# A state-space layer on one core: the eight groups of tap loads issued by GpSimd instead of SyncE

## The chip, the cores and the metric

The kernel runs on 1 core of one Trainium2 chip. The metric is the device time of one execution in microseconds (us); the median of several runs is compared. All data are 32-bit floats.

## What is computed

Two blocks of a model run one after the other on 256 positions (and 256 of context): first an attention layer with low-rank keys (MLA) and a state-space layer (S5), then a block with two kinds of attention and a gated convolution. The change lies in the S5 layer. Cut to what matters:

```python
def _s5_direction(u_ctx, u_lat, lam, dt, bmat, cmat):
    lam_bar = jnp.exp(lam * dt[:, None])
    b_bar = ((lam_bar - 1.0) / lam)[..., None] * bmat
...
    def step(h, u_chunk):
        bu = jnp.einsum('btgs,gps->btgp', u_chunk.astype(jnp.complex64), b_bar)
        a = jnp.broadcast_to(lam_bar, bu.shape)
        _, xs = lax.associative_scan(_ssm_combine, (a, bu), axis=1)
        xs = xs + powers[None] * h[:, None]
        y = jnp.einsum('btgp,gsp->btgs', xs, cmat).real
        return xs[:, -1], y
...
u_l, g_l = jnp.split(h_lat @ w_in, 2, axis=-1)
for direction in range(2):
...
    y_l = y_l + yl
y = jax.nn.gelu(y)
ya, yb = jnp.split(y @ w_glu + b_glu, 2, axis=-1)
return ((ya * jax.nn.sigmoid(yb)) * jax.nn.silu(g)) @ w_out
```

There are 128 groups of 16 channels with 64 complex states each, and the sum runs over both directions in time.

## The kernel before

**How the S5 layer is tiled.** Time is cut into blocks of L = 8 steps. Within a block the output is a product of the inputs with a small table of taps (the direct influence of one step on another); over the blocks it comes from the states, which a recurrence on VectorE carries. The 128 groups are worked on in NB = 4 quarters q of 32, each in two halves hq, and a quarter has 8 units u (numbered 8q to 8q + 7). The tables are made earlier, during the attention layer, and stored to DRAM: `mb` (inputs to states) and `mc` (states to outputs), 512 KB for each of the 32 units, and the taps (`k_scratch`). The layer's inputs u go through DRAM too, to change their layout.

**What TensorE does** (its program begins at L416). After the input projection (`s5_tile`, L709) come, per quarter, `additions(q)` (L722: inputs times `mb`, into the states) and `outputs(q)` (L737). `outputs` waits for `states(q)` from VectorE and then, for each half, waits for the taps (`t_in`, L741), multiplies u by them (signal `yt_mm`) and adds four units, each behind a wait for its `mc` block (signal `yc_mm`). The order is outputs(0) after 13 of the 16 u tiles, outputs(1) after the 16th, outputs(2) after the gates' tiles, and outputs(3) right after outputs(2) and one set of transposes.

**The buffers.** There is one tile for the taps, `tt_sb` (L269, 128 partitions by 16 by 128), so the taps of a half can be loaded only when the half before has been multiplied. `mc_in` and `mb_in` hold three units each, so block u can be loaded when unit u - 3 is done. The weights have a ring of three slots of 2 MB.

**The queues.** SyncE issues every load of the kernel, in the order that is written out by hand at L2145 to L2219, and it waits before each for the buffer to be free; ScalarE issues the stores to DRAM (taps: L1118). All that stands behind a waiting load on SyncE waits too. A group of taps (`t_load`, L2130) is eight loads of 128 KB, one for each j of the 8 steps, each to 16 partitions in rows of 128 floats. It waits for the taps' stores (`k_out`), then for the tile:

```python
for kp in (4 * q + 2 * hq, 4 * q + 2 * hq + 1):
    sp.wait_ge(*S.at("k_out%d" % (kp % 2), kp))
if q or hq:
    sp.wait_ge(*S.at("yt_mm", (q, 0) if hq else (q - 1, 1)))
else:
    sp.wait_ge(*S.at("x1", 3))
```

Further helpers on SyncE's queue are `mc_load` (L2123), `mb_load` (L2116), `u_load` (L2105: 16 loads of 64 KB) and `ring_load` (L2064: weights). GpSimd has no program of its own here.

Of the kernel before, what the change touches and what calls it, by code (L numbers as in the profile page):

```python
# [20 lines left out]
P = 128  # L21
# [16 lines left out]
GS, NG, NP = 16, 128, 64  # L38
L = 8
NC = 2 * T // L  # L40
NCL = T // L
NB = 4
# [91 lines left out]
def dview(ap, offset, *steps):  # L134
    return bass.AP(tensor=ap.tensor, offset=ap.offset + offset, ap=[list(s) for s in steps])


def build(nc, a, out, counts, places):
    with ExitStack() as stack:
        S = Signals(nc, stack, counts)  # L140
        block = stack.enter_context(nc.Block())
# [3 lines left out]
        k_dram = nc.dram_tensor("k_scratch", [NU // 2, P, 15 * GS], F32).ap()  # L145
# [123 lines left out]
        tt_sb = take(16, P)  # L269
# [1789 lines left out]
                    tt(x[:, t, cols], at_bank("down", n, t), x[:, t, cols], ALU.add).then_inc(*S.up("res3", (n, t)))  # L2059


        @block.sync
        def _(sp):
            def ring_load(i):  # L2064
                src, shape, freed, parts = loads[i]
                if i >= SLOTS:
                    sp.wait_ge(*S.at(*loads[i - SLOTS][2]))
                o = slot(i, *shape)
                if parts is None:
                    sp.dma_start(o, src).then_inc(*S.up(f"slot{i % SLOTS}", i, by=16))  # L2070
                else:
                    for n, part in enumerate(parts):
                        sp.dma_start(o[:, n], part).then_inc(*S.up(f"slot{i % SLOTS}", i, by=16))
# [31 lines left out]
            def u_load(q):  # L2105
                for i in (4 * q + 2, 4 * q + 3):
                    sp.wait_ge(*S.at("u_out%d" % (i % 2), i))
                if q >= 2:
                    sp.wait_ge(*S.at("yc_mm", 8 * (q - 2) + 7))
                for j in range(L):  # L2110
                    for par in range(2):
                        src = dview(u_dram, (par * 64 + 16 * q) * GS * 2 * T + j * NC, (2 * T, GS), (GS * 2 * T, 16), (1, NC))
                        o = u_sb[16 * j:16 * j + 16, q % 2, par * 16 * NC:(par + 1) * 16 * NC].rearrange("p (g c) -> p g c", g=16)
                        sp.dma_start(o, src).then_inc(*S.up("u_load%d" % (q % 2), q, by=16))  # L2114

            def mb_load(u0, u1):  # L2116
                for u in range(u0, u1):
                    if u >= 3:
                        sp.wait_ge(*S.at("st_mm", u - 3))
                    sp.wait_ge(*S.at("mbt_out%d" % (u % 2), u))  # L2120
                    sp.dma_start(mb_in[:, u % 3, :], mb_dram[u]).then_inc(*S.up("mb_in%d" % (u % 3), u, by=16))

            def mc_load(u0, u1):  # L2123
                for u in range(u0, u1):
                    if u >= 3:
                        sp.wait_ge(*S.at("yc_mm", u - 3))
                    sp.wait_ge(*S.at("mc_out%d" % (u % 3), u))
                    sp.dma_start(mc_in[:, u % 3, :].rearrange("p (a n) -> p a n", a=8), mc_dram[u]).then_inc(*S.up("mc_in%d" % (u % 3), u, by=16))

            def t_load(q, hq):  # L2130

                for kp in (4 * q + 2 * hq, 4 * q + 2 * hq + 1):
                    sp.wait_ge(*S.at("k_out%d" % (kp % 2), kp))
                if q or hq:
                    sp.wait_ge(*S.at("yt_mm", (q, 0) if hq else (q - 1, 1)))
                else:
                    sp.wait_ge(*S.at("x1", 3))
                for j in range(L):
                    src = dview(k_dram, (4 * q + 2 * hq) * P * 240 + (7 - j) * GS, (240, GS), (16 * 240, 16), (1, P))
                    sp.dma_start(tt_sb[16 * j:16 * j + 16, :, :], src).then_inc(*S.up("t_in", (q, hq), by=16))  # L2140

            def ring(key):
                ring_load(load_no[key])

# [39 lines left out]
            mb_load(0, 3)  # L2184
            mc_load(0, 3)
            ring(("s5in", 1))
            t_load(0, 0)
            u_load(0)
            ring(("s5in", 3))
            mb_load(3, 11)  # L2190
            u_load(1)
            ring(("s5in", 5))
            mb_load(11, 19)
            t_load(0, 1)
            mc_load(3, 8)
            t_load(1, 0)
            mc_load(8, 11)
            ring(("s5in", 6))
            u_load(2)
            mb_load(19, 27)  # L2200
            ring(("s5in", 7))
            t_load(1, 1)
            mc_load(11, 16)
            t_load(2, 0)
            mc_load(16, 19)
            u_load(3)
            for i in range(first_glu, first_glu + 1):
# [1 line left out]
            mb_load(27, 32)  # L2209
            for i in range(first_glu + 1, first_glu + 3):  # L2210
                ring_load(i)
            t_load(2, 1)
            mc_load(19, 24)
            t_load(3, 0)
            mc_load(24, 27)
            t_load(3, 1)
            mc_load(27, 32)
            for i in range(first_glu + 3, len(loads)):
                ring_load(i)  # L2219
# [54 lines left out]
```

## Time and profile before

| | |
|---|---|
| median of 3 runs | 1917.85 us (1917.71 to 1918.23) |
| the profiled execution | 1918.97 us, of which the span from the first to the last instruction is 1917.2 us |
| TensorE busy | 1636.9 us (85%) |
| VectorE, ScalarE, GpSimd busy | 737.8, 358.0 and 0.2 us |
| loads from `k_scratch` (taps) | 64 of 128 KB, median 6.2 us from issue to landing |
| loads from `mc_scratch`, `mb_scratch` | 32 each of 512 KB, median 7.1 and 4.7 us |
| loads from `u_scratch` | 64 of 64 KB, median 2.9 us |

The page counts busy time of each engine over the whole span. TensorE's share is that of its instructions, and its waits lie in single places, so the places are read from timelines: one row is a run of instructions of one line, with its start, its length, the number of instructions, and in brackets how long the engine stood idle before it and what ended the wait. SyncE's rows (SPq) are issues of transfers, not the transfers. "To landing" is the time from an issue to the moment its data have arrived. The 16 DMA engines' busy share is the sum of the transfers' times over 16 engines; it can exceed 1, as transfers overlap within an engine.

### The profile page before, as it was taken

How to read it: one execution, taken by the hardware profiler on the slowest of the kernel's cores; microseconds unless marked ns; L12 is line 12 of the kernel's file. 1: busy time of each engine (PE TensorE's matmuls, PEld its weight loads, DVE VectorE, ACT ScalarE, POOL GpSimd, SP SyncE). 2: the span in 40 equal slices, each digit the busy share in tenths (PEclk: the TensorE clock that was granted, in tenths of full speed). 3: DMA queues.
4: the chain of work that ended last, by engine and by line, in shares of the span. 5: the costliest groups of instructions: out<-in, count | busy, mean ns of one | idle time of the engine just before them, and what ended most of it. 6: DMA issues, size and time to landing. Idle time of an engine off the chain costs nothing.

```text
span 1917.2 us, 22257 instructions
## 1 busy us (share of the span) xinstructions
PE 1636.9 (85%) x9036; PEld 1069.1 (56%) x9036; DVE 737.8 (38%) x1540; ACT 358.0 (19%) x834; POOL 0.2 (0%) x4
## 2 busy tenths in 40 slices
PE   2999859979989875887668499999979998899999
PEld 1555535545555444454457488888434554488854
DVE  3889714434458977077065100011130111123310
ACT  0222222222211222121212110000021344121100
POOL 0000000000000000000000000000000000000000
PEclk8999879989999987998879799999989999989999
DMA  8545630030096564455794933534434221434442
GB/s 248 198 138 191 197 143 1 2 120 1 1 261 227 158 231 126 138 179 153 213 203 144 222 120 132 174 133 169 160 118 159 104 88 45 158 105 156 152 139 81
DMA packets 228839, 272.57 MB, mean 142 GB/s; under 512 B 66608, under 2 KB 143746, under 8 KB 228482
## 3 DMA queue, kind: packets, MB, share of 16 engines
q1 hardware_dynamic: 180912, 222.19, 37.0%
q10 hardware_dynamic: 47825, 48.95, 7.4%
q8 instruction: 73, 1.20, 0.3%
q14 instruction: 29, 0.23, 0.0%
HBM read 230.35 MB, written 40.76 MB: 141 GB/s over the span
## 4 chain that ended last, share of the span: by engine, by line
PE 76%; DVE 7%; DMA 6%; SPq 4%; ACT 4%; issue 3%; ACTq 1%; DVEq 0%
PE bank L419 72%; PE bank L422 3%; DMA memory<-mb_scratch 2%; DMA memory<-mc_scratch 2%; ACT memory L1185 1%; SPq L2140 1%; SPq L2092 1%; DMA mc_scratch<-memory 1%; SPq L2114 1%; DVE memory L1768 1%; DVE memory L1780 1%; SPq L2079 1%; DVE memory L1787 1%; DMA memory<-in_w_mod 0%; SPq L2070 0%
## 5 line engine op out<-in xcount | busy, mean ns | idle before, releaser
L419 PE MATMUL bank<-memory 128*128 128x256 f32 (+8 forms) x8272 | 1537.0, 389 | 155.0 <-DMA memory<-mc_scratch 51.7
L419 PEld LDWEIGHTS bank<-memory 128*128 128x128 f32 (+4 forms) x8272 | 975.6, 170 | 672.3 <-issue 454.2
L422 PE MATMUL bank<-memory 128*128 128x128 f32 (+1 forms) x764 | 115.1, 294 | 121.3 <-DVE memory L1848 20.4
L422 PEld LDWEIGHTS bank<-memory 128*128 128x128 f32 (+1 forms) x764 | 94.4, 151 | 171.1 <-issue 115.0
L1891 DVE TENSOR_TENSOR memory<-memory 128x256 f32<-128x256 f32 x56 | 23.3, 416 | 156.6 <-ACT memory L1264 156.6
L2045 DVE SCALAR_TENSOR_TENSOR memory<-bank,memory 128x255 f32<-128x255 f32 x44 | 21.0, 478 | 113.6 <-ACT memory L1416 113.6
L1938 DVE TENSOR_SCALAR memory<-bank,memory 128x256 f32<-128x256 f32 x16 | 6.6, 478 | 148.4 <-PE bank L419 148.4
L1768 DVE TENSOR_REDUCE memory<-bank 128x1 f32<-128x512 f32 (+1 forms) x48 | 33.1, 691 | 56.9 <-PE bank L419 55.5
L1106 ACT ACTIVATE memory<-bank 128x512 f32<-128x512 f32 x64 | 34.8, 595 | 105.8 <-PE bank L422 104.4
L1185 ACT ACTIVATE memory<-bank,memory 128x512 f32<-128x512 f32 (+1 forms) x64 | 36.2, 578 | 90.6 <-DVE memory L1771 90.6
L1945 DVE TENSOR_TENSOR memory<-memory 128x256 f32<-128x256 f32 x16 | 6.7, 420 | 105.8 <-ACT memory L1316 105.8
L1316 ACT ACTIVATE memory<-bank,memory 128x256 f32<-128x256 f32 x16 | 6.3, 474 | 214.2 <-PE bank L419 214.2
L1416 ACT ACTIVATE memory<-bank,memory 128x256 f32<-128x256 f32 x44 | 22.4, 560 | 125.9 <-PE bank L419 125.9
L1262 ACT ACTIVATE memory<-bank 128x128 f32<-128x128 f32 x64 | 26.5, 414 | 52.8 <-PE bank L419 52.6
L1660 DVE TENSOR_TENSOR memory<-memory 128x512 f32<-128x512 f32 x32 | 22.1, 691 | 24.8 <-PE bank L422 24.0
L1795 DVE TENSOR_TENSOR memory<-bank,memory 128x512 f32<-128x512 f32 x16 | 11.1, 692 | 49.2 <-PE bank L419 49.2
L1991 DVE TENSOR_REDUCE memory<-bank 128x1 f32<-128x128 f32 x8 | 2.3, 291 | 71.5 <-PE bank L419 71.5
L2059 DVE TENSOR_TENSOR memory<-bank,memory 128x512 f32<-128x512 f32 x4 | 2.8, 692 | 69.8 <-PE bank L419 69.8
L1244 ACT ACTIVATE memory<-bank 128x512 f32<-128x512 f32 x16 | 9.6, 597 | 103.5 <-PE bank L419 103.5
L1275 ACT ACTIVATE memory<-bank 64x512 f32<-64x512 f32 x16 | 9.5, 591 | 96.8 <-PE bank L419 96.6
L1264 ACT ACTIVATE memory<-bank 128x128 f32<-128x128 f32 x64 | 27.4, 428 | 0.0
L1831 DVE TENSOR_TENSOR memory<-bank,memory 128x512 f32<-128x512 f32 x12 | 8.2, 684 | 49.4 <-PE bank L419 40.9
(224 smaller groups left out, 885.5 us busy)
## 6 DMA issues: line engine op xcount, KB each, us to landing
memory<-in_s_w_glu SPq DMA_DIRECT2D x16, 2048.0 KB, 8.8
memory<-in_w_mod SPq DMA_DIRECT2D x12, 2048.0 KB, 12.9
memory<-in_w_ffn_up SPq DMA_DIRECT2D x22, 1024.0 KB, 6.3
memory<-in_w_in SPq DMA_DIRECT2D x10, 2048.0 KB, 7.7
mb_scratch<-memory ACTq DMA_DIRECT2D x32, 512.0 KB, 2.9
mc_scratch<-memory ACTq DMA_DIRECT2D x32, 512.0 KB, 4.2
memory<-in_s_w_in SPq DMA_DIRECT2D x8, 2048.0 KB, 11.0
memory<-mb_scratch SPq DMA_DIRECT2D x32, 512.0 KB, 4.7
```

The lines of the kernel that those rows point to most:

```text
L419: return nc.tensor.matmul(o, l, r, start=start, stop=stop, skip_group_check=free)
L422: return nc.tensor.transpose(o, i, ident[0:n, 0:n])
L1106: A(mbt_(u)[:, dr * 512:(dr + 1) * 512], at_bank("mbT", u, dr), ACT.Copy).then_inc(*S.up("mbt", (u, dr)))
L1185: A(o, i, ACT.Exp, bias=st0[:, 24 + 4 * (h % 2) + t:25 + 4 * (h % 2) + t], scale=MLA_SCALE, accum_out=st0[:, 32 + 4 * (h % 2) + t:33 + 4 * ...
L1262: A(over(xs_ctx[:, n:n + 1], (32, 2), (8, 2), (64, NCL)), over(b[:, 256 * dr + 31 * dr:256 * dr + 31 * dr + 1], (P, 2), (64, 2), (1 - 2 * ...
L1264: ins = A(over(xs_lat[:, q % 2, 64 + n:65 + n], (32, 2), (8, 2), (64, NCL)), over(b[:, 256 * dr + 32 + 31 * dr:256 * dr + 33 + 31 * dr], ( ...
L1416: A(cg[:, n, half, :], at_bank("up", f, half)[:, i * T:(i + 1) * T], ACT.Identity, scale=column("conv_w2", fb), bias=column("conv_b", fb)) ...
L1660: tt(o[0], w[0], b[0], ALU.mult).then_inc(*S.up("unit_op", (u, 0)))
L1768: ins = V.tensor_reduce(st0[:, 48 + c + t:49 + c + t + (t == 2)], i, AX, ALU.max)
L1780: ts(o, o, st0[:, 56 + c + t:57 + c + t], None, ALU.mult).then_inc(*S.up("pn", (h, t)))
L1891: tt(tmp(2 * n), at_(v, c + 64 * (i - 1)), r1, ALU.mult).then_inc(*S.up("step", (q, i, 2 * n)))
L2045: link(stt(o[:, 1:T], b[:, 0:T - 1], column("conv_w1", fb), o[:, 1:T], ALU.mult, ALU.add))
```

## The change

`t_load` moves, unchanged in its waits and its transfers, from SyncE to a program of its own on GpSimd, which calls it for all eight groups in order. SyncE's calls of it are removed; the order of what stays there is the same.

```diff
+        @block.gpsimd
+        def _(pool):
+
+            def t_load(q, hq):
+
+                for kp in (4 * q + 2 * hq, 4 * q + 2 * hq + 1):
+                    pool.wait_ge(*S.at("k_out%d" % (kp % 2), kp))
+                if q or hq:
+                    pool.wait_ge(*S.at("yt_mm", (q, 0) if hq else (q - 1, 1)))
+                else:
+                    pool.wait_ge(*S.at("x1", 3))
+                for j in range(L):
+                    src = dview(k_dram, (4 * q + 2 * hq) * P * 240 + (7 - j) * GS, (240, GS), (16 * 240, 16), (1, P))
+                    pool.dma_start(tt_sb[16 * j:16 * j + 16, :, :], src).then_inc(*S.up("t_in", (q, hq), by=16))
+
+            for q in range(NB):
+                for hq in range(2):
+                    t_load(q, hq)
...
             ring(("s5in", 1))
-            t_load(0, 0)
             u_load(0)
...
             mb_load(11, 19)
-            t_load(0, 1)
             mc_load(3, 8)
-            t_load(1, 0)
             mc_load(8, 11)
             ring(("s5in", 6))
             u_load(2)
             mb_load(19, 27)
             ring(("s5in", 7))
-            t_load(1, 1)
             mc_load(11, 16)
-            t_load(2, 0)
             mc_load(16, 19)
             u_load(3)
...
-            t_load(2, 1)
             mc_load(19, 24)
-            t_load(3, 0)
             mc_load(24, 27)
-            t_load(3, 1)
             mc_load(27, 32)
```

On SyncE, at outputs(0), the queue before reads as follows, from the `mb` blocks of quarter 1 to the u loads of quarter 2 (L2121 is `mb_load`, L2140 the taps (0,1) and (1,0), L2128 `mc_load`, L2070 a weight, L2114 `u_load`):

```order
L2121 DMA memory<-mb_scratch 128x1024 x8
L2140 DMA memory<-k_scratch 16x16x128 x8
L2128 DMA memory<-mc_scratch 128x1024 x5
L2140 DMA memory<-k_scratch 16x16x128 x8
L2128 DMA memory<-mc_scratch 128x1024 x3
L2070 DMA memory<-in_s_w_in 128x8x512
L2114 DMA memory<-u_scratch 16x16x64 x16
```

And now, in the same place (lines are 19 further down in this part of the file up to `mc_load`, and the 8 `mc` blocks are those two groups of 5 and 3):

```order
L2140 DMA memory<-mb_scratch 128x1024 x8
L2147 DMA memory<-mc_scratch 128x1024 x8
L2089 DMA memory<-in_s_w_in 128x8x512
L2133 DMA memory<-u_scratch 16x16x64 x16
L2140 DMA memory<-mb_scratch 128x1024 x8
```

Both groups of taps are gone from the queue, and the `mc` blocks follow the `mb` blocks directly.

On GpSimd, whose whole order before is the start-up (one ISA instruction and four memsets), stands now:

```order
L2267 ISA
L2267 MEMSET const-float32-0.0 128x1
L2267 MEMSET const-float32-1.0 128x1
L2267 MEMSET const-bfloat16-1.0 128x1
L2267 MEMSET const-uint8-127 128x1
L2062 UNCONDITIONAL_BRANCH
L2075 DMA memory<-k_scratch 16x16x128 x64
L139 UNCONDITIONAL_BRANCH
```

All 64 tap loads stand there, with nothing between them. The orders of TensorE, VectorE and ScalarE are the same as before.

## Rows read from the trace of the kernel before

**Rows 1.** The page: busy us, share of the span, instructions of each engine.

```profile
PE 1636.9 (85%) x9036; PEld 1069.1 (56%) x9036; DVE 737.8 (38%) x1540; ACT 358.0 (19%) x834; POOL 0.2 (0%) x4
```

**Rows 2.** Timeline of SyncE's issues: start us, length us, engine, line, transfer, count.

```profile
889.79 4.28 SPq L2140 DMA_DIRECT2D memory<-k_scratch  x8
...
906.52 5.08 SPq L2140 DMA_DIRECT2D memory<-k_scratch  x8
911.70 1.36 SPq L2128 DMA_DIRECT2D memory<-mc_scratch  x3
...
961.74 10.28 SPq L2140 DMA_DIRECT2D memory<-k_scratch  x8
...
1058.77 7.40 SPq L2140 DMA_DIRECT2D memory<-k_scratch  x8
...
1090.60 4.77 SPq L2140 DMA_DIRECT2D memory<-k_scratch  x8
```

**Rows 3.** All tap issues (ns, minimum/median/maximum; first and last start) and landings.

```profile
L2140 SPq DMA_DIRECT2D memory<-k_scratch x64: 318/449/3329, 755.3 to 1094.9; - x64
...
DMA to landing us min/median/max: 2.8/6.2/10.3
```

**Rows 4.** Timeline of TensorE: start us, length us, instructions [idle before <- what ended it].

```profile
900.37 7.58 PE L419 MATMUL bank<-memory 64*32 64x128 f32 x160 [7.92 <-DMA memory<-mc_scratch]
911.13 15.04 PE L419 MATMUL bank<-memory 64*32 64x128 f32 x64 [3.18 <-DMA memory<-mc_scratch]
936.36 4.83 PE L419 MATMUL bank<-memory 128*64 128x64 f32 x96 [10.19 <-DMA memory<-u_scratch]
...
979.53 7.26 PE L419 MATMUL bank<-memory 64*32 64x128 f32 x160 [15.13 <-DMA memory<-mc_scratch]
...
1072.56 6.84 PE L419 MATMUL bank<-memory 64*32 64x128 f32 x160 [11.12 <-DMA memory<-mc_scratch]
1081.87 1.11 PE L419 MATMUL bank<-memory 64*32 64x128 f32 x32 [2.48 <-DMA memory<-mc_scratch]
...
1088.56 6.41 PE L419 MATMUL bank<-memory 128*32 128x128 f32 x128 [2.16 <-issue]
1101.79 7.57 PE L419 MATMUL bank<-memory 64*32 64x128 f32 x160 [6.83 <-DMA memory<-mc_scratch]
```

**Rows 5.** Windows: stretch, its us, busy us of five engines, clock, DMA share, GB/s.

```profile
889.80:901.30 11.50, 3.58 (x116) 3.24 (x113) 10.83 (x22) 0.00 (x0) 0.00 (x0) 0.77 1.04 227
961.70:980.50 18.80, 3.67 (x116) 3.33 (x117) 18.25 (x55) 0.00 (x0) 0.00 (x0) 0.66 1.08 262
1058.80:1073.50 14.70, 3.58 (x116) 3.24 (x112) 4.83 (x9) 1.15 (x5) 0.00 (x0) 0.77 1.09 292
```

**Rows 6.** Landings of the eight taps (0,1), first issued at 889.8, last at 893.6.

```profile
DMA to landing us min/median/max: 3.1/4.3/5.6
```

**Rows 7.** ScalarE's sixteen stores to the taps' scratch: issue times in ns.

```profile
L1118 ACTq DMA_DIRECT2D k_scratch<-memory x16: 325/1518/3475, 117.5 to 712.7; - x16
```

**Rows 8.** SyncE's timeline: the mc load released by unit 20, ahead of taps (3,0).

```profile
1077.72 0.32 SPq L2128 DMA_DIRECT2D memory<-mc_scratch  x1
```

**Rows 9.** Landing of the 2 MB weight load issued at 919.3.

```profile
DMA to landing us min/median/max: 11.3/11.3/11.3
```

**Rows 10.** Landings of two such weight loads, issued at 802.0 and 847.8.

```profile
DMA to landing us min/median/max: 9.2/9.4/9.7
```

**Rows 11.** Landing of the mc load issued at 906.1, taps (1,0) behind it.

```profile
DMA to landing us min/median/max: 5.0/5.0/5.0
```

**Rows 12.** Landing of the last mc load, issued at 1107.5.

```profile
DMA to landing us min/median/max: 3.5/3.5/3.5
```

**Rows 13.** The three mc loads behind taps (3,1): issues and landings.

```profile
L2128 SPq DMA_DIRECT2D memory<-mc_scratch x3: 376/382/393, 1095.5 to 1096.4; - x3
...
DMA to landing us min/median/max: 6.3/7.0/7.7
```

**Rows 14.** VectorE's copies from SBUF to SBUF between 889.8 and 905 us.

```profile
L1921 DVE COPY memory<-memory x4: 293/293/293, 893.7 to 903.4; 128x256 f32<-128x256 f32 x4
```

More of the change, by code:

```diff
@@ L2128, in mc_load @@
                     sp.dma_start(mc_in[:, u % 3, :].rearrange("p (a n) -> p a n", a=8), mc_dram[u]).then_inc(*S.up("mc_in%d" % (u % 3), u, by=16))
[L2130 to L2140, printed above, removed]
             def ring(key):
```

## Prediction

> **What bounds the kernel now.** I read the page's busy line first: TensorE works 1636.9 us of the 1917.2 us span, and GpSimd does four memsets, 0.2 us in all [rows 1]. So the queue that the loads go to is empty, and what the change is worth is decided where TensorE stands still near a tap load. The timeline of SyncE's issues gives the places [rows 2]: eight groups of eight tap loads, of which one, (0,0), is issued at 755.3 [rows 3], 130 us before its use, and seven between 889 and 1100 us. The timeline of TensorE then shows which of them it feels [rows 4]. In each half of an output stage TensorE multiplies by the taps, adds three units whose mc blocks lie ready, waits for the fourth block, multiplies by it, and needs the next taps. The waits for that fourth block are 7.92, 15.13, 11.12 and 6.83 us in stages 0 to 3, and at 1088.56 it stands 2.16 us; that row names no releaser, but what can be late there is taps (3,0), released some 12 us before. One unit takes 1.1 us (the row at 1081.87). A tap load is issued when the previous taps are used up, since there is one tile for them; the mc load behind it was free to go about 1 us later, but SyncE was still issuing taps.
>
> Last I read the table of windows over three such stretches [rows 5]: the 16 DMA engines are busy 1.04, 1.08 and 1.09 of the time (above 1 because transfers overlap in an engine). So TensorE waits there for transfers, and SyncE's issue time is only a part of it: the eight taps of (0,1) are issued within 4.28 us [rows 2], but the first lands 3.1 us after its issue and the last 5.6 us after its own [rows 6], so 889.8 + 3.1 = 892.9 and 893.6 + 5.6 = 899.2: 0.9 us per tap load of 128 KB.
>
> **The change, part by part.** It removes 64 issues from SyncE and adds 64 on GpSimd, with the same waits and the same bytes. GpSimd can start each group when its tile is free; nothing else is queued there except the next group. What the change costs or brings is how late the last tap lands.
>
> Let p be GpSimd's time for one issue. The shortest way from an issue to its landing here is 2.8 us [rows 3], of which 0.3 us is the issue, so the last tap lands X = 8p + 2.5 us after its tile is free. No row shows a DMA on GpSimd. Bounds for p: SyncE issues the same load in 0.45 us (median), 3.33 us at the longest [rows 3]. Between them I take 1.5 us, from the nearest row by an engine other than SyncE on the same scratch: ScalarE's stores to it, 1.518 us in the median [rows 7]. That is a choice, as ScalarE's rows hold stalls too. So X = 14.5 us.
>
> Now the time that each group had, from the tile's release (first issue, [rows 2]) to its use (end of the wait plus 1.1 us, [rows 4]):
> - (0,1): 900.37 + 1.1 - 889.79 = 11.7 us; 14.5 makes TensorE wait 2.8 us longer.
> - (1,1): 979.53 + 1.1 - 961.74 = 18.9 us; there is room.
> - (2,1): 1072.56 + 1.1 - 1058.77 = 14.9 us; room, barely.
> - (3,0): the release is one unit before SyncE's mc issue at 1077.72 [rows 8], about 1076.6; use at 1088.56, so 12.0 us: 2.5 us longer.
> - (3,1): 1101.79 + 1.1 - 1090.60 = 12.3 us: 2.2 us longer.
> - (1,0) has some 50 us, from 906.52 to shortly before 961.74, (2,0) more, (0,0) 130 us: nothing up to p = 5.
>
> For (1,1) and (2,1) I book no gain: their stretches are filled with transfers (1.08 and 1.09, [rows 5]), a 2 MB weight load among them, and the bytes are the same. Taps: 2.8 + 2.5 + 2.2 = +7.5 us.
>
> Two gains stand against it. First, SyncE no longer stands before taps (1,0) for 5.08 us before three mc loads at 911.70 [rows 2]; these landed in the way of the weight load after them, which took 11.3 us [rows 9] where two others took 9.2 and 9.7 [rows 10]. TensorE waits 10.19 us for the u loads behind it, until 936.36 [rows 4]. Of the 1.9 us difference I take 1.5. Second, the last mc block of a first stage half landed 5.0 us after its issue with taps right behind it [rows 11], 3.5 us without (the last of all, [rows 12]), and TensorE waits 3.18 us for it at 911.13 [rows 4]. The taps now start before it, but at a slower pace: 0.5 us each at two such places, 1.0 us. The sum is +7.5 - 1.5 - 1.0 = +5.0 us, on the profiled execution 1918.97 + 5.0 = 1924.0. The median of the runs, 1917.85, is 1.1 us below that execution, so I forecast 1923 us.
>
> A rule that speaks against any gain here is in the Trainium skill, "DMA: Bandwidth & Descriptors", section "Issuing engines are not separate DMA queues": loads from all issuing engines share the same 16 DMA engines, so a second issuer saves its sequencer's time only. The shares near 1.1 [rows 5] agree, and by this rule alone the sum would be that of rival 2 below. The same page's section "Latency and other measured facts" puts the first byte from GpSimd at about 1 us; with that as p, an estimate, X would be 10.5 us and the sum -1.2 - 1.5 - 1.8 - 2.5 = -7.0 us.
>
> **Rivals.**
> 1. *Faster: SyncE's issue time was the wait.* GpSimd issues in 0.9 us or less, and the fourth mc block passes the taps. The last tap then lands 3.1 + 7 x 0.9 = 9.4 us after release, plus 1.2 us for the one mc load that must also come through (three of them, issued from 1095.5 to 1096.4, land 6.3 to 7.7 us later, [rows 13]: 1.15 us apart). 10.6 us against 11.7, 12.0 and 12.3 is -1.1 - 1.4 - 1.7 = -4.2, with the gains -6.7 us: 1911. It decides below p of about 1.0. For it: SyncE's 0.45 us. Against: the busy DMA engines.
> 2. *No change: the transfers decide.* An issue of up to 1.2 us, but all three mc blocks pass ahead of the last taps: 9.4 + 3 x 1.2 = 13.0 us, so +1.3 + 1.0 + 0.7 = +3.0, less 2.5: 1918. For it: the shares of [rows 5].
> 3. *Much slower: GpSimd's issue becomes the bound.* At p = 2.5, X = 22.5: 10.8 + 3.6 + 7.6 + 10.5 + 10.2 = +42.7 us, and the gains go, as taps (1,0) then run into the u loads: 1961. At 3.33, X = 29.1: 17.4 + 10.2 + 14.2 + 17.1 + 16.8 = +75.7 us: 1994. It decides above p = 2.0. Against it: only SyncE's longest issues are that long, and those stand behind a 2 MB load.
> 4. *VectorE holds GpSimd up.* VectorE works 10.83 of 11.5 us and 18.25 of 18.8 us beside groups (0,1) and (1,1) [rows 5]. If GpSimd's issue stood still for all of it, (0,1) would be late by 2.8 + 10.8 and (1,1) by 14.5 + 18.2 - 18.9 = 13.8 us: +30 us with the rest, 1948. If only VectorE's copies held it, 4 x 0.29 us near (0,1) [rows 14], 1924. The Trainium skill, "SBUF — State Buffer", section "SBUF: two separate sides", says that VectorE's two-port copies lock GpSimd out of writing descriptors. By that rule it is the small version; no row here shows GpSimd and VectorE together.
>
> That GpSimd does not take the loads over can be left out: its order of instructions holds all 64.
>
> **How the numbers follow.** What a measurement of this kernel can tell from no change is about 0.2%, 3.8 us. The forecast's own case is p from 1.2 (X = 12.1, +0.5 us for the taps, 1916) to 2.0 (X = 18.5, 6.8 + 3.6 + 6.5 + 6.2 = +23.1, less some 1.5 of gains: 1939), chance 0.42. Rival 1 has 0.20, rival 2 0.12, rival 3 0.22, rival 4 0.04. Faster by over 0.2% is rival 1: 0.20. Within: rival 2 and the forecast up to p of 1.45, 0.13 of its 0.42: 0.25. Slower: the rest of the forecast, rivals 3 and 4: 0.55. The likeliest case's own range is 1916 to 1939; for 8 in 10 it runs from 1910, under rival 1, to 1962, which leaves out half of rival 3.
>
> **What would show it.** GpSimd's issue rows give p at once, and the span from the first issue of a group to its last landing gives X. If the forecast holds, TensorE waits for taps (its releaser a k_scratch load) ahead of the second half of stages 0 and 3 and for (3,0), the waits for the fourth mc block shrink to 2 or 3 us, those of stages 1 and 2 change little in sum, and the u wait at 936 shrinks by 1 to 2 us. It is wrong if p lies below 1.2 or above 2.0, if taps land much later than X with p as measured, or if the time moves in another stretch than 885 to 1115 us.

## The result, and the profile after

The changed kernel takes 1929.06 us (median of 5 runs, 1924.99 to 1933.4) beside 1917.85 us of the kernel before (median of 5 runs, 1911.67 to 1922.93). The ratio is 1.0061, with a 95% interval of 1.0033 to 1.0089: slower, by about 11 us. The forecast was 1923 us with a range of 1910 to 1962. The profiled execution of the changed kernel, 1924.99 us, is the shortest of its five, so its end understates the loss: 10.6 us are lost where the taps are loaded (the table below), and 4.6 of them come back behind that stretch, in work that the change does not touch. No cause was sought for these 4.6 us.

**GpSimd's own part** comes first, since the prediction's sum began with it: the line of all 64 tap issues (ns, minimum/median/maximum, first and last start), and their landings.

```profile
L2075 POOL DMA_DIRECT2D memory<-k_scratch x64: 562/562/675, 750.0 to 1108.5; - x64
...
DMA to landing us min/median/max: 3.2/7.0/12.3
```

GpSimd takes 0.56 us for an issue, nearly as little as SyncE's 0.45 [rows 3], and almost always the same. The timeline of GpSimd (start us, length us, count, and in brackets the idle time before) shows the groups:

```profile
888.31 4.43 POOL L2075 DMA_DIRECT2D memory<-k_scratch  x8 [133.75 <-PE bank L419]
...
1081.37 4.43 POOL L2075 DMA_DIRECT2D memory<-k_scratch  x8 [15.29 <-PE bank L419]
1097.96 2.22 POOL L2075 DMA_DIRECT2D memory<-k_scratch  x4 [12.15 <-PE bank L419]
1106.80 2.23 POOL L2075 DMA_DIRECT2D memory<-k_scratch  x4 [6.61 <-issue]
```

A group is out after 4.43 us. On the critical chain (start us, us, what) its first issue comes 0.57 us after the end of the multiplication that frees the tile:

```profile
887.74 0.02 issue
...
888.31 3.87 POOL memory L2075 x7
```

In the kernel before, the same multiplication ended at 889.71 and SyncE's first issue came at 889.79 [rows 2]. GpSimd's last group alone is cut in two by a pause of 6.61 us, to which the second and the eleventh experiment come back.

**TensorE's timeline** shows what became of the waits [rows 4]:

```profile
893.81 1.20 PE L419 MATMUL bank<-memory 64*32 64x128 f32 x32 [3.33 <-DMA memory<-mc_scratch]
904.56 5.60 PE L419 MATMUL bank<-memory 128*32 128x128 f32 x128 [9.54 <-DMA memory<-k_scratch]
914.19 16.69 PE L419 MATMUL bank<-memory 64*32 64x128 f32 x64 [4.03 <-DMA memory<-mc_scratch]
940.70 5.36 PE L419 MATMUL bank<-memory 128*64 128x64 f32 x96 [9.82 <-DMA memory<-u_scratch]
...
981.57 7.29 PE L419 MATMUL bank<-memory 64*32 64x128 f32 x160 [15.34 <-DMA memory<-mc_scratch]
992.66 21.46 PE L419 MATMUL bank<-memory 64*32 64x128 f32 x208 [3.80 <-DMA memory<-mc_scratch]
...
1076.96 7.38 PE L419 MATMUL bank<-memory 64*32 64x128 f32 x160 [13.15 <-DMA memory<-mc_scratch]
1088.40 1.23 PE L419 MATMUL bank<-memory 64*32 64x128 f32 x32 [4.07 <-DMA memory<-mc_scratch]
...
1095.42 5.74 PE L419 MATMUL bank<-memory 128*32 128x128 f32 x128 [2.39 <-issue]
1105.33 1.10 PE L419 MATMUL bank<-memory 64*32 64x128 f32 x32 [4.16 <-DMA memory<-mc_scratch]
1114.43 6.46 PE L419 MATMUL bank<-memory 128*32 128x128 f32 x128 [8.00 <-DMA memory<-k_scratch]
...
1125.14 5.13 PE L419 MATMUL bank<-memory 128*128 128x256 f32 x23
```

Two rows of the kernel before, from the same view, complete those of [rows 4]: the last mc block of stage 1, and the start of the next stage (the layer's output gate, recognized by its 128x256 form).

```profile
990.14 21.49 PE L419 MATMUL bank<-memory 64*32 64x128 f32 x208 [3.35 <-DMA memory<-mc_scratch]
...
1114.52 10.74 PE L419 MATMUL bank<-memory 128*128 128x256 f32 x49
```

What was one wait for a fourth mc block, 7.92 us at 900.37, is now two: 3.33 us for that block and 9.54 us for taps. From the release of the tile for (0,1) (889.71 before, 887.74 now) to the wait's end for the last mc block of stages 0, 1 and 2 (stage q is `outputs(q)`) and to the start of the gate, the stretches are:

| from, to | before | after | difference |
|---|---|---|---|
| release (0,1), last mc block of stage 0 | 911.13 - 889.71 = 21.4 | 914.19 - 887.74 = 26.4 | +5.0 |
| to the last mc block of stage 1 | 79.0 | 78.5 | -0.5 |
| to the last mc block of stage 2 | 91.7 | 95.7 | +4.0 |
| to the start of the gate | 32.7 | 36.7 | +4.1 |

That is 12.6 us, all of it between 885 and 1125 us. The release itself came 2.0 us earlier, so the gate starts 10.6 us later than before; the medians differ by 11.2. It is idle time, not slower work. The windows from 885 us to the gate, of the kernel before and of the changed one, in the columns of [rows 5]:

```profile
885.00:1114.50 229.50, 147.74 (x2089) 117.08 (x2088) 84.89 (x220) 39.25 (x112) 0.00 (x0) 0.82 0.74 189
...
885.00:1125.00 240.00, 145.57 (x2083) 115.75 (x2083) 82.93 (x214) 39.17 (x112) 31.05 (x56) 0.81 0.69 181
```

TensorE is busy for 145.57 us where it was for 147.74, at a mean clock of 0.81 for 0.82, and stands idle for 12.7 us more.

**Why the taps are late** stands in the table of transfers over the stretch from the first issue of (0,1) to its last landing, 888.3 to 904.6 (queue: packets, MB, share of 16 engines; then issues, KB each, median us to landing):

```profile
DMA packets 1086, 3.39 MB, mean 208 GB/s; under 512 B 208, under 2 KB 208, under 8 KB 1084
...
q1 hardware_dynamic: 576, 2.10, 54.0%
q0 software_dynamic: 384, 1.05, 35.0%
...
memory<-mc_scratch SPq DMA_DIRECT2D x4, 512.0 KB, 8.9
memory<-k_scratch POOLq DMA_DIRECT2D x8, 128.0 KB, 8.8
```

and before, from the first issue of the group to the end of the unit behind TensorE's wait, 889.8 to 901.4:

```profile
DMA packets 2677, 2.65 MB, mean 229 GB/s; under 512 B 176, under 2 KB 2224, under 8 KB 2675
...
memory<-mc_scratch SPq DMA_DIRECT2D x3, 512.0 KB, 7.1
memory<-k_scratch SPq DMA_DIRECT2D x8, 128.0 KB, 4.3
```

Before, the taps' 1.05 MB went first and the mc blocks after them, in the order in which TensorE needs them; the last tap landed some 9.5 us after the release (893.6 + 5.6 [rows 6]). Now it lands 16.8 us after it, for four mc blocks, 2.10 MB, run beside the taps: SyncE, freed of the taps, issues each block as soon as its buffer is free, the first lands earlier, TensorE gets on, frees the next buffer, and a fourth block is issued too. The blocks land at 893.8, 897.8, 903.0 and 904.9. TensorE has two blocks that it cannot use yet, the third is about to land, and it waits for taps. The Trainium skill, "DMA: Bandwidth & Descriptors", section "Queues, rings and completion order", says that each DMA engine takes turns between the queues that have work, packet by packet. The trace agrees as far as it goes: both queues moved in the same 16.3 us, at 54.0 and 35.0% of the engines, and three blocks landed between the first tap (891.8) and the last (904.5).

### The profile page after: what moved, and what is told of

Read it like the earlier page. It is cut to its first block, busy times and chain, and to the rows that moved or that the text cites. A ratio compares the mean times of both kernels' runs of the same rounds, so it can differ in the third digit from the quotient of the medians.

```text
span 1923.2 us, 22257 instructions
## 1 busy us (share of the span) xinstructions
PE 1630.8 (85%) x9036; PEld 1065.6 (55%) x9036; DVE 737.8 (38%) x1540; ACT 358.3 (19%) x834; POOL 35.8 (2%) x68
## 4 chain that ended last, share of the span: by engine, by line
PE 75%; DMA 8%; DVE 6%; ACT 4%; issue 3%; SPq 3%; POOL 0%; ACTq 0%; DVEq 0%; POOLq 0%
PE bank L419 72%; PE bank L422 3%; DMA memory<-mc_scratch 3%; DMA memory<-mb_scratch 2%; ACT memory L1185 1%; DMA memory<-k_scratch 1%; SPq L2111 1%; DMA mc_scratch<-memory 1%; SPq L2133 1%; DVE memory L1768 1%; DVE memory L1780 1%; SPq L2098 1%; DVE memory L1787 1%; DMA memory<-in_w_mod 0%; POOL memory L2075 0%
## 5 line engine op out<-in xcount | busy, mean ns | idle before, releaser
L2075 POOL DMA_DIRECT2D memory<-k_scratch x64 | 35.6, 564 | 1073.0 <-DVE memory L1848 749.6
L1795 DVE TENSOR_TENSOR memory<-bank,memory 128x512 f32<-128x512 f32 x16 | 11.1, 692 | 49.0 <-PE bank L419 49.0
L2059 DVE TENSOR_TENSOR memory<-bank,memory 128x512 f32<-128x512 f32 x4 | 2.8, 692 | 69.8 <-PE bank L419 69.8
```

Of the source, the lines that this page charges most:

```text
L2075: pool.dma_start(tt_sb[16 * j:16 * j + 16, :, :], src).then_inc(*S.up("t_in", (q, hq), by=16))
```

## The experiments

T is the theory that the loss is the order: two queues share the DMA engines, where one queue had put every transfer in the order of need. Its rivals are named with each run. The times are medians, the ratios those to the kernel before on the same chip, and the last column is the start of the gate in each profiled execution, against 1114.52 before. That start is from one execution each, and two executions can differ by some us where their kernels do not: runs 8 and 9 leave the u wait ahead of stage 1 at 936.94 and 933.04, and no edit between them lies ahead of it. mc7 and mc23 are the mc blocks of units 7 and 23, the last of stages 0 and 2.

| run | us | ratio, 95% interval | gate, us |
|---|---|---|---|
| change | 1929.06 | 1.0061, 1.0033 to 1.0089 | +10.6 |
| mc blocks held back | 1929.19 | 1.0067, 1.0048 to 1.0086 | +12.1 |
| first group on SyncE | 1927.09 | 1.0062, 1.0045 to 1.0080 | +8.4 |
| no GpSimd, mc first | 1921.74 | 1.0032, 1.0015 to 1.0050 | +13.1 |
| held, and first group on SyncE | 1923.63 | 1.0045, 1.0027 to 1.0063 | +6.4 |
| taps held too | 1918.97 | 1.0026, 1.0010 to 1.0041 | +2.6 |
| second halves alone | 1922.51 | 1.0043, 1.0028 to 1.0057 | +6.8 |
| first halves alone | 1920.73 | 1.0026, 1.0014 to 1.0038 | +3.3 |
| before, weights moved | 1900.89 | 0.9928, 0.9906 to 0.9951 | -13.7 |
| and a second tile | 1895.60 | 0.9885, 0.9870 to 0.9900 | -24.7 |
| that, with the change | 1907.16 | 0.9948, 0.9935 to 0.9960 | -10.0 |
| second tile, third weight moved | 1886.59 | 0.9851, 0.9827 to 0.9875 | -32.4 |

The profiled execution of the fourth row was the longest of its ten (1932.09 us), so its gate start overstates its loss.

**1. The mc blocks held back.** The changed kernel; SyncE waits for the urgent taps before the later mc blocks.

```diff
-            mc_load(3, 8)
+            mc_load(3, 4)
+            sp.wait_ge(*S.at("t_in", (0, 1)))
+            mc_load(4, 8)
...
+            sp.wait_ge(*S.at("t_in", (3, 0)))
```

(The same for (1,1), (2,1) and (3,1).)

> The changed kernel, with SyncE waiting for the taps to land (t_in) before it issues the second and third mc block of stages' second halves, and before the first three of stage 3; the first (awaited) mc block still goes at once. Theory T (transfers: mc blocks that SyncE issued behind the taps now share the DMA engines with them and make the taps land late): last tap of (0,1) lands 11 to 12 us after its tile is free instead of 16.8, (2,1) and (3,0) earlier by 2 us each, total 8 to 12 us below the changed kernel, so 0.995 to 1.002 of the kernel before. Rival R (GpSimd's queue itself is slow, whatever else is in flight): taps land as late as in the changed kernel, the mc blocks later still, ratio 1.006 or more.

TensorE's timeline of this run:

```profile
900.03 1.93 PE L419 MATMUL bank<-memory 128*32 128x128 f32 x32 [4.12 <-DMA memory<-k_scratch]
903.61 3.64 PE L419 MATMUL bank<-memory 64*32 64x128 f32 x64 [1.64 <-DMA memory<-mc_scratch]
909.10 1.94 PE L419 MATMUL bank<-memory 64*32 64x128 f32 x32 [1.85 <-DMA memory<-mc_scratch]
917.66 17.64 PE L419 MATMUL bank<-memory 64*32 64x128 f32 x64 [6.62 <-DMA memory<-mc_scratch]
```

The taps of (0,1) land 11.2 us after their release, as T said and R did not; but the time is the 1.006 or more that R forecast. The blocks that were held are now late themselves (1.64, 1.85), and mc7, the last of the stage, is waited for 6.62 us where it was 3.18 [rows 4]: GpSimd issues the taps of (1,0), which have 50 us to spare, the moment their tile is free (902.58), and they share with the one block that TensorE wants (issued at 905.6, landed 12.0 us later). T had looked at one half of the order only.

**2. The first group on SyncE.** The changed kernel with (0,0) back in SyncE's queue, so that GpSimd has 56 loads (SyncE's group counts its landings on a semaphore of its own).

```diff
-                    t_load(q, hq)
+                    if q or hq:
+                        t_load(q, hq)
...
+            t_load(0, 0)
```

> The changed kernel, with group (0,0) alone issued by SyncE again, so that GpSimd issues 56 loads, not 64. Theory S (GpSimd can issue about 60 such loads and then has to let the earlier ones land first): no group is split any more, the 6.6 us pause inside (3,1) is gone, its last tap lands 14 to 16.8 us after release instead of 17.0, gain 0 to 3 us. Rival (the pause comes from the transfers in flight there): (3,1) is split again after 4 loads, with a pause of 5 us or more.

GpSimd's last group is whole again:

```profile
1095.31 4.43 POOL L2075 DMA_DIRECT2D memory<-k_scratch  x8 [12.21 <-PE bank L419]
```

So the pause goes when the loads are fewer. But TensorE still waits 10.21 us for the taps of (3,1), until 1111.72, 17 us after their release: without the pause four mc blocks, 2.10 MB, fill the time beside them. Neither the pause nor where (0,0) stands decides the loss.

**3. No GpSimd, three mc blocks ahead of the taps.** The kernel before, with the order of its one queue changed so that the mc blocks run ahead of the taps as they do in the changed kernel.

```diff
+            mc_load(3, 6)
             t_load(0, 1)
-            mc_load(3, 8)
+            mc_load(6, 8)
```

(The same in the other stages.)

> The kernel before, all loads on SyncE, with the three mc blocks of the second halves put ahead of the taps in the queue, in all four stages; GpSimd issues nothing. Theory T (who comes first in the DMA engines decides): TensorE's wait moves from the fourth mc block to the taps, which land 13.5 to 16 us after release at (0,1) and (3,1), ratio 1.002 to 1.006. Rival R (the loss comes from GpSimd as the issuer): within 0.2% of the kernel before.

```profile
894.51 1.11 PE L419 MATMUL bank<-memory 64*32 64x128 f32 x32 [1.73 <-DMA memory<-mc_scratch]
906.53 6.70 PE L419 MATMUL bank<-memory 128*32 128x128 f32 x128 [10.91 <-DMA memory<-k_scratch]
```

The picture of the changed kernel's TensorE, a short wait for mc and a long one for taps, without one load on GpSimd. Its ratio, 1.0032, lies in T's range and is half of the loss: an order with mc blocks ahead of the taps costs without a second issuer (the interval's lower end, 1.0015, still lies within R's 0.2%). It is not the changed kernel's order exactly. In one queue the taps also stand behind SyncE's wait for the buffers of all three blocks, and the first is issued only at 893.26; GpSimd issued it at 888.31.

**4. Both edits of 1 and 2.**

> The first two edits together: (0,0) on SyncE, and the later mc blocks held until the taps have landed. Theory T with S: taps of (0,1), (3,0) and (3,1) land 10.5 to 12 us after release, the pause is gone, ratio 0.993 to 1.000. Rival R: 1.005 or more.

The time, 1.0045, lies between the two forecasts, and its interval reaches into R's but not into T's. TensorE still waits 5.00 us for mc7 (at 916.52) and 3.41 for mc23 (1088.28), each issued beside taps of the next stage: the half that the first run had shown.

**5. The taps held too.** Run 4, and GpSimd waits before (1,0), (2,0) and (3,0) for the mc block that TensorE wants.

```diff
                     pool.wait_ge(*S.at("yt_mm", (q, 0) if hq else (q - 1, 1)))
+                    if not hq:
+                        pool.wait_ge(*S.at("mc_in%d" % ((8 * q - 1) % 3), 8 * q - 1))
```

> Kernel: the run before last (SyncE holds back the later mc blocks until the urgent taps have landed; the first group of taps is SyncE's) and, new, GpSimd issues the groups (1,0), (2,0) and (3,0) only once the mc block that TensorE waits for at that moment (7, 15, 23) has landed. Theory T (the loss is the order in the DMA engines that two queues share; GpSimd's issue costs nearly nothing): the waits for mc7 and mc23 fall from 5.00 and 3.41 us to 3.2 and 2.6 or less, mc7 lands within 5 us of its issue, and with the order of the kernel before restored the ratio to it is 0.998 to 1.003. Rival R (a tap load that GpSimd issues is dearer by itself: its start after the release, 0.56 us per issue, its landing): the ratio stays at 1.004 or more although the mc waits fall.

```profile
903.06 5.26 PE L419 MATMUL bank<-memory 64*32 64x128 f32 x96 [1.49 <-DMA memory<-mc_scratch]
908.59 15.03 PE L419 MATMUL bank<-memory 64*32 64x128 f32 x64 [0.28 <-DMA memory<-mc_scratch]
...
1087.41 1.93 PE L419 MATMUL bank<-memory 128*32 128x128 f32 x32 [5.77 <-issue]
```

The wait for mc7 is nearly gone and the one for mc23 is 1.76, as T said, and the ratio falls to 1.0026, inside T's range, where R wanted 1.004 or more (the interval ends just there). It does not reach 1. An order over two queues can be had only by waiting for a landing, and each such wait adds a transfer's way (an mc block issued at 899.61, when the taps had landed, lands 3.4 us later); (3,0), held for mc23, is now late itself (5.77 us; the row names no releaser). These waits need not be all of the last 0.26%. At (0,1) the taps and the one block issued with them were through 11.3 us after the release here, 1.86 MB at 166 GB/s, and 10.6 us after it in the kernel before, where part of two more blocks came in the same time, 2.24 MB at 211 GB/s. So something of R is left beside the order, 0.5 us of it the later first issue (0.57 us after the release for 0.08). How the 0.26% is divided was not separated.

**6 and 7. One part of the change alone.** GpSimd issues only the four second halves (q,1), or only the four first halves (q,0); the rest stand on SyncE where they stood.

```diff
-                for hq in range(2):
-                    t_load(q, hq)
+                t_load(q, 1)
...
+            t_load(1, 0)
             mc_load(8, 11)
```

> Kernel: of the changed kernel only the four second-half groups (q,1) are issued by GpSimd; the first-half groups (q,0) stand in SyncE's queue where they stood before. T: the taps of (0,1), (2,1) and (3,1) still land 2 to 5 us later than before, since three mc blocks are issued beside them, and the waits for mc7 and mc23 are those of the kernel before (3.2 and 2.5 us); ratio 1.002 to 1.005. R (a cost per load on GpSimd, whatever its place): half of the loss, as in the run with the other half, 1.003 in both.

> Kernel: of the changed kernel only the four first-half groups (q,0) are issued by GpSimd; the second-half groups (q,1) stand in SyncE's queue where they stood before. T: TensorE waits for the fourth mc block of each stage as before (7.9, 15.1, 11.1, 6.8 us) and for no taps there; the waits for mc7 and mc23 are 1 to 2 us longer than before, since the taps of the next stage pass them; ratio 1.001 to 1.003, less than the run with the second halves. R (a cost per load): the same ratio in both, 1.003.

TensorE's wait at the second half of stage 0, second halves on GpSimd:

```profile
903.91 5.34 PE L419 MATMUL bank<-memory 128*32 128x128 f32 x128 [8.58 <-DMA memory<-k_scratch]
```

and first halves on GpSimd:

```profile
897.35 5.27 PE L419 MATMUL bank<-memory 64*32 64x128 f32 x128 [8.52 <-DMA memory<-mc_scratch]
...
1085.10 1.94 PE L419 MATMUL bank<-memory 64*32 64x128 f32 x32 [5.80 <-DMA memory<-mc_scratch]
```

0.43% and 0.26%: together the change's 0.61% and a little more. Both ratios lie in T's ranges, but the two intervals overlap, so the times do not part T from a cost per load; the waits speak for T. With the second halves on GpSimd TensorE waits for taps, with the first halves for the fourth mc block as before (8.52, 14.90, 12.49, 6.63 us), and the loss stands at mc23, 5.80 for 2.48 us, where T had said 1 to 2 us more; at mc7, 3.52 us, it is smaller than T said. With the second halves mc23 is waited for 3.55 us, where T had the 2.5 of the kernel before.

**8. The weights moved.** If bytes ahead of awaited bytes decide, the kernel before has such bytes of its own: 2 MB weight loads ahead of the taps in stages 1 and 2, where the DMA shares were 1.08 and 1.09 [rows 5]. All on SyncE:

```diff
-            ring(("s5in", 7))
             t_load(1, 1)
...
             u_load(3)
-            for i in range(first_glu, first_glu + 1):
-                ring_load(i)
             mb_load(27, 32)
-            for i in range(first_glu + 1, first_glu + 3):
+            ring(("s5in", 7))
+            for i in range(first_glu, first_glu + 2):
                 ring_load(i)
...
-            for i in range(first_glu + 3, len(loads)):
+            for i in range(first_glu + 2, len(loads)):
```

> Kernel: the kernel before, all loads on SyncE, with two loads of 2 MB (the last of the input weights, and the third of the gate-output weights) moved behind the loads that TensorE awaits first; which engine issues is not touched. T (what TensorE awaits is decided by the bytes that stand ahead in the shared DMA engines): the wait of stage 1 falls from 15.13 to 8 us or so, that of stage 2 from 11.12 to 8 or less, the wait for mb at 1018.7 falls by some us; together 8 to 14 us, ratio 0.992 to 0.996. Rival: the weight loads are only late elsewhere, and TensorE waits for them where they now stand; ratio 0.998 or more.

```profile
970.92 7.51 PE L419 MATMUL bank<-memory 64*32 64x128 f32 x160 [8.09 <-DMA memory<-mc_scratch]
...
1058.75 6.57 PE L419 MATMUL bank<-memory 64*32 64x128 f32 x160 [8.36 <-DMA memory<-mc_scratch]
```

15.13 us became 8.09 and 11.12 became 8.36: 0.9928, as T said.

**9. A second tile for the taps** in stages 2 and 3, in the buffer of the mb blocks, which is dead by then: (2,1), (3,0) and (3,1) can be loaded one half-stage earlier. The mc blocks are ordered anew around them, and one of the two moved weights goes behind (2,1). The diff is against the kernel before, without the waits for the tiles and the loop of the weights.

```diff
+        tt_2 = mb_in.rearrange("p a n -> p (a n)")[:, 0:16 * P].rearrange("p (a n) -> p a n", a=16)
...
+            ring_load(first_glu)
             t_load(2, 1)
-            mc_load(19, 24)
+            ring_load(first_glu + 1)
+            mc_load(19, 22)
             t_load(3, 0)
-            mc_load(24, 27)
+            mc_load(22, 26)
             t_load(3, 1)
-            mc_load(27, 32)
+            mc_load(26, 32)
```

> Kernel: the run with the weights moved (all loads on SyncE) and, in stages 2 and 3, a second tile for the taps in a buffer that is dead by then, so that the groups (2,1), (3,0) and (3,1) can be issued one half-stage earlier; SyncE's queue is written in that order. T (after the weights are out of the way, what TensorE waits for there is the way of the taps and of the mc blocks through one set of DMA engines, and the release of the one tile starts it too late): the wait of 8.36 us in stage 2 goes nearly whole, the one of 7.10 us in stage 3 falls to 4 or less; the span loses 8 to 14 us more, ratio to the kernel before 0.985 to 0.990. Rival: the mc blocks alone, at 1.2 us each through three buffers, set the pace; then the waits only change their place and the ratio stays at 0.991 or more.

```profile
1048.15 3.15 PE L424 MATMUL bank<-memory 64*32 64x128 f32 x96 [3.55 <-DMA memory<-mc_scratch]
1053.92 1.11 PE L424 MATMUL bank<-memory 64*32 64x128 f32 x32 [2.62 <-DMA memory<-mc_scratch]
1059.59 3.64 PE L424 MATMUL bank<-memory 64*32 64x128 f32 x64 [4.56 <-DMA memory<-mc_scratch]
...
1074.49 7.60 PE L424 MATMUL bank<-memory 64*32 64x128 f32 x160 [5.79 <-DMA memory<-mc_scratch]
```

The ratio is inside T's range. The waits are not what T said: the 8.36 us of stage 2 are three smaller waits, 10.7 us in sum, and 5.79 remain in stage 3. From the first tap multiplication of stage 2 to the gate it takes 49.1 us (1040.74 to 1089.81), where run 8 took 54.3 (1046.53 to 1100.83). So 5.2 of the 11.0 us by which the gate starts earlier lie where the edit is; the others stand ahead of it, 3.9 of them already at the u wait ahead of stage 1, which the edit does not touch.

**10. The change on that kernel.** All eight groups on GpSimd again, otherwise as run 9.

> Kernel: the run with the weights moved and the second tile, with all eight groups of taps issued by GpSimd: the change under study, made on the faster kernel. T (the loss of the change is that it gives up SyncE's order): the taps of (0,1) still share with three mc blocks and land about 5 us later; (2,1) and (3,1) have time and cost nothing by themselves, but (3,0) is issued at once, ahead of the mc blocks 19 to 21 that TensorE wants first; ratio 0.003 to 0.007 above that of the run with the second tile. R (late taps alone cost): only (0,1) is felt, 0.001 to 0.003 above.

```profile
904.75 5.30 PE L424 MATMUL bank<-memory 128*32 128x128 f32 x128 [8.61 <-DMA memory<-k_scratch]
```

0.9948 for 0.9885: 11.6 us, the whole loss of the change once more, on a kernel in which (2,1) has time. The gate starts 14.7 us later. At (0,1) TensorE waits 3.26 and 8.61 us where run 9 had one wait of 8.40; at (1,1), which cost nothing in the changed kernel with a weight load in the stretch, it waits 2.88 and 8.66 for 8.07; and an mc block that was issued beside the taps (3,0) takes 12.7 us to land.

**11. Sixteen more loads on GpSimd**, the first u loads, between (0,0) and (0,1): a single execution, 1930.21 us.

> Kernel: the changed kernel, and the 16 loads of the first u on GpSimd as well, between the groups (0,0) and (0,1): 80 loads in all. If GpSimd pauses after its 60th load, whichever load that is, the pause now stands between the fourth and the fifth load of (2,1), the group (3,1) is issued without one, and the pause ends about 1 us after the loads in flight have landed (1.01 us in the changed kernel, where the fourth load of (3,1) landed at 1105.79 and the fifth was issued at 1106.80). If the pause belongs to the place, it stays in (3,1). Time: as the changed kernel within 4 us.

```profile
1061.50 2.23 POOL L2075 DMA_DIRECT2D memory<-k_scratch  x4 [70.68 <-PE bank L419]
1063.94 2.34 POOL L2075 DMA_DIRECT2D memory<-k_scratch  x4 [0.21 <-issue]
...
1099.93 4.45 POOL L2075 DMA_DIRECT2D memory<-k_scratch  x8 [13.52 <-PE bank L419]
```

The break moved with the count, to after the 60th load, and (3,1) is whole. But it lasts 0.21 us, while the fourth load of the group landed only at 1072.79. So the second half of the expectation, that the pause lasts until the loads in flight have landed, falls; what sets its length stays open.

**12. A third weight moved**, on run 9: the one ahead of the u loads of quarter 2.

```diff
-            ring(("s5in", 6))
             u_load(2)
...
             mc_load(11, 16)
+            ring(("s5in", 6))
+            u_load(3)
             t_load(2, 0)
             mc_load(16, 19)
-            u_load(3)
```

> Kernel: the run with the weights moved and the second tile (all loads on SyncE), with a third 2 MB weight load moved as well: the one that stands ahead of the u loads for which TensorE waits 10 us near 933, and in whose way the prediction put taps and mc blocks (its gain of 1.5 us that did not come). It now stands behind the mc blocks of stage 1. T (bytes ahead decide): the wait for u falls from 9.98 us to 3 to 6, and the weight is not missed where it now stands; ratio to the kernel before 0.984 to 0.987. Rival (SyncE's 16 issues of 0.49 us each set when the last u load lands, so the weight was in nobody's way): the wait stays at 8 us or more and the ratio at 0.988 or above.

```profile
929.88 4.53 PE L424 MATMUL bank<-memory 128*64 128x64 f32 x96 [2.53 <-DMA memory<-mb_scratch]
...
994.31 4.60 PE L424 MATMUL bank<-memory 128*64 128x64 f32 x96 [6.54 <-DMA memory<-mb_scratch]
```

The wait of 9.98 us for u is gone, which is more than T forecast; 2.53 us for an mb block stand in its place. Some of the gain is given back at 994.31, in the stretch that the weight and the u loads of quarter 3 were moved to: TensorE waits 6.54 us for an mb block there, where run 9 waited 0.18 us for u and 1.89 for mb. So the weight is missed a little where it now stands, against T. At 0.9851 this is the fastest of all (its interval and that of run 9 touch), 29.7 us below the kernel before on the same chip, with every load on SyncE.

## Why the prediction came out as it did

The forecast of 1923 us was 6 us short of 1929.06, with the right sign and inside its range. Its steps fared less well than that, and the sign owes something to luck: TensorE does wait for taps at (0,1) and (3,1), as forecast, but not because GpSimd issues slowly.

- **"Let p be GpSimd's time for one issue ... I take 1.5 us"** failed: p is 0.56, near the lower bound of 0.45. The nearest row, ScalarE's stores, was a wrong neighbour. The prediction called itself wrong for a p below 1.2, and in this step it was. With its own formula, X = 8p + 2.5, the measured p gives 7.0 us, no group late, and a faster kernel.
- **X, the 14.5 us from release to landing,** was near in size and wrong in cause. By the same reckoning (release to end of the wait, plus 1.1 where an mc block ends it) the groups took 16.8 us for (0,1), 19.2 for (1,1), 17.0 for (2,1), 14.6 for (3,0) and 17.0 for (3,1). What fills them is the mc blocks' bytes, not issues; in (3,1) of the changed kernel it is also the pause, without which the mc blocks take its place (run 2). Rival 2 had the mechanism, all three mc blocks ahead of the last taps, at X = 13.0; it missed that a block which lands early frees its buffer for a fourth. The sum of the five against the times they had is +14.9 us, for the +7.5 of the sum: (0,1) +5.1 for +2.8, (2,1) +2.1 for nothing, (3,1) +4.8 for +2.2, and (3,0) +2.6 as forecast.
- **The gains did not come.** The u wait went from 10.19 to 9.82 us, not down by 1.5: with taps out of SyncE's way, taps (1,0) and mc blocks still moved the same bytes ahead of the weight. What that wait hung on was the weight itself, as run 12 shows. The waits for the last mc block of stages 0 and 1 rose, 3.18 to 4.03 and 3.35 to 3.80, where 0.5 us less each was booked, and mc23's, 2.48 to 4.07, had no term: the prediction saw the taps start before that block, "but at a slower pace"; the group (1,0) is out in 4.43 us where SyncE took 5.08 [rows 2]. (That block, 7, ends the second half of stage 0, not a first half.)
- **Rival 1, SyncE's issue time was the wait,** had p right and failed all the same: below p of 1.0 it promised 1911 us. It let one mc block pass the taps; three did, and a fourth ran beside them.
- **Rival 4, VectorE holds GpSimd up,** is out: an issue takes 562 ns in the median and 675 at most, while VectorE was busy 12.70 of 16.30 us (the first row below this list, from the table of windows over group (0,1)), and (3,0) is 2.6 us late with VectorE idle (the second row). The lock-out that the Trainium skill describes ("SBUF — State Buffer", section "SBUF: two separate sides") is not to be seen in the first row: one of VectorE's copies (0.29 us) ran at 891.72, among the group's issues, and these took 562 to 564 ns. The row's granted clock is 0.70, a mean between the two levels, 1.2 and 2.4 GHz, where [rows 5] had 0.77: TensorE stood idle for longer and had less of the stretch at the higher level.
- **The stretch** was right: the time moved between 885 and 1115 us and a little beyond.
- The rule that a second issuer saves its sequencer's time only (the Trainium skill, "DMA: Bandwidth & Descriptors", section "Issuing engines are not separate DMA queues") agrees with these runs as far as it goes: SyncE was spared 64 issues of 0.45 us, and no time was gained. The prediction read it as "no change"; run 3 shows the part that was not weighed, that a second issuer also gives up the order of the first.

```profile
888.30:904.60 16.30, 3.42 (x116) 2.84 (x111) 12.70 (x23) 1.18 (x2) 4.43 (x8) 0.70 0.93 208
...
1080.80:1095.50 14.70, 6.79 (x140) 5.69 (x144) 0.00 (x0) 2.50 (x6) 4.43 (x8) 0.73 0.96 224
```

The columns are the stretch, its us, the busy us of TensorE, its weight loads, VectorE, ScalarE and GpSimd, the granted clock, the DMA share and GB/s.

## What to carry to other kernels

A hand-ordered DMA queue is a list of priorities, and it is worth what the order is worth: before splitting it, list which transfers will then run beside the one that is awaited, and count their bytes. Loads with slack hurt too when they start early, as (1,0) did the wait for mc7 in run 1. Where a kernel waits for transfers, look for large loads with slack ahead of small awaited ones in the same queue: three such weights and one spare buffer gave 1.5% here, while the change of issuing engine cost 0.6%.

## What was not expected of the hardware

- GpSimd issues a load of 128 KB in 256 rows of 512 bytes in 0.56 us, and its time does not stretch when the DMA engines are full: 562 to 564 ns at (1,1), where their share was 1.01. SyncE's does, up to 3.33 us [rows 3], in the same place of the kernel before.
- The loads that GpSimd issues stand on the page as a queue of their own, in packets of some 2.7 KB in the mean, where before, with the same loads on SyncE, 2224 of the 2677 packets of that stretch were under 2 KB:

```profile
q0 software_dynamic: 3072, 8.39, 2.2%
```

- GpSimd stops after its 60th load: 6.61 us in the changed kernel, 6.47 in run 1, 4.72 in run 10, 0.21 in run 11; with 56 loads or 32 there is no break. What stops it was not found.
